# Another slot for some scores and value products of the attention, in the table that weaves it into the projections

### What does this kernel compute?

```python
def moba_mixer(h, w_qkv, q_gain, k_gain, w_o, pos):
    B, S, _ = h.shape
    q, k, v = jnp.split(h @ w_qkv, 3, axis=-1)
    q = rope(rms_norm(q.reshape(B, S, A_HEADS, A_HEAD_DIM), q_gain), pos)
    k = rope(rms_norm(k.reshape(B, S, A_HEADS, A_HEAD_DIM), k_gain), pos)
    v = v.reshape(B, S, A_HEADS, A_HEAD_DIM)
    o = moba_attention(q.transpose(0, 2, 1, 3), k.transpose(0, 2, 1, 3), v.transpose(0, 2, 1, 3))
    return o.transpose(0, 2, 1, 3).reshape(B, S, D_MODEL) @ w_o
...
# in moba_attention
s_own = jnp.einsum('bhqd,bhkd->bhqk', q_c, k_own, preferred_element_type=jnp.float32) * scale
s_own = jnp.where(kpos[None, :] <= qpos[:, None], s_own, NEG)
...
p = jax.nn.softmax(jnp.concatenate(scores, axis=-1), axis=-1).astype(v.dtype)
out = jnp.einsum('bhqk,bhkd->bhqd', p_parts[0], v_own)
```

### What was edited?

Two of the four rows of the table are changed. Entry h is the slot of head h. The scores (with their mask and exponentials) of heads 1, 4 and 5 stand one slot later, and so does their normalising, which follows S by one slot; of head 6 the entry of the scores is the same before and after. The value products of heads 0 to 3 and of head 6 stand one slot earlier. The transposes and the output copies keep their slots.

```diff
-S_AT = [14, 14, 16, 18, 20, 21, 23, 24]
+S_AT = [14, 15, 16, 18, 21, 22, 23, 24]
 P_AT = [16, 17, 18, 20, 23, 24, 25, 26]
-A_AT = [21, 22, 22, 23, 25, 26, 27, 27]
+A_AT = [20, 21, 21, 22, 25, 26, 26, 27]
 O_AT = [21, 22, 22, 23, 26, 27, None, None]
```

### What did one profiled run look like?

The page is one execution under the profiler, slowest core; times in us unless marked ns, Lnnn a source line. Parts: engine busy times, 40 slices in busy tenths (PEclk is TensorE's granted clock), DMA queues, the critical chain, the costliest instruction groups (busy, mean ns, idle before and its releaser), DMA issues.

```text
span 696.0 us, 8770 instructions
## 1 busy us (share of the span) xinstructions
PE 670.8 (96%) x3281; PEld 558.6 (80%) x3281; DVE 424.6 (61%) x456; ACT 326.9 (47%) x371; POOL 56.5 (8%) x51
## 2 busy tenths in 40 slices
PE   2997999999999999999999999999999999999998
PEld 2875877788888888888888778778888888888886
DVE  2899756677777534447984445535468777753430
ACT  3854565465555333435444554553355555533320
POOL 3396500000000000000000000000000000000000
PEclk9999999999999999999999999999999999999999
DMA  8964244746655555564556454454646665555600
GB/s 289 336 228 146 97 121 121 227 139 191 190 203 184 182 184 196 188 205 135 187 193 223 129 176 139 163 181 140 200 145 190 189 194 191 194 190 182 211 1 30
DMA packets 81468, 121.92 MB, mean 175 GB/s; under 512 B 2032, under 2 KB 43152, under 8 KB 81440
## 3 DMA queue, kind: packets, MB, share of 16 engines
q1 hardware_dynamic: 80736, 119.55, 52.9%
q0 software_dynamic: 496, 1.90, 1.0%
q10 hardware_dynamic: 208, 0.08, 0.0%
HBM read 120.47 MB, written 1.05 MB: 175 GB/s over the span
## 4 chain that ended last, share of the span: by engine, by line
PE 84%; DVE 8%; ACT 3%; issue 2%; DMA 2%; POOL 1%; SPq 0%; DVEq 0%; ACTq 0%
PE acc L462 22%; PE acc L422 16%; PE acc L424 16%; PE acc L423 16%; PE acc L465 11%; DVE lo L860 3%; ACT hi L648 2%; DMA x<-in_x 2%; POOL small L378 1%; PE scr L478 1%; DVE rot L922 1%; DVE small L908 1%; DVE h_both L869 1%; PE scr L595 1%; PE scr L607 0%
## 5 line engine op out<-in xcount | busy, mean ns | idle before, releaser
L860 DVE TENSOR_TENSOR lo<-raw,hi 128x2048 fp32r<-128x2048 f32 x112 | 257.4, 2300 | 139.7 <-ACT hi L648 139.3
L648 ACT ACTIVATE hi<-raw 128x2048 fp32r<-128x2048 f32 x112 | 214.4, 1916 | 133.8 <-PE acc L424 133.8
L462 PE MATMUL acc<-h_both,hi 128*128 128x512 f32 x640 | 226.5, 399 | 0.0
L465 PE MATMUL acc<-h_both,lo 128*128 128x256 f32 x640 | 179.7, 281 | 0.0
L462 PEld LDWEIGHTS acc<-h_both,hi 128*128 128x128 f32 x640 | 120.3, 188 | 29.9
L465 PEld LDWEIGHTS acc<-h_both,lo 128*128 128x128 f32 x640 | 120.9, 189 | 0.0
L422 PE MATMUL acc<-hi,aT_hi 128*128 128x512 f32 x256 | 99.7, 389 | 0.0
L423 PE MATMUL acc<-lo,aT_hi 128*128 128x512 f32 x256 | 99.6, 389 | 0.0
L424 PE MATMUL acc<-hi,aT_lo 128*128 128x512 f32 x256 | 99.6, 389 | 0.0
L422 PE MATMUL acc<-hi,h_both 128*128 128x512 f32 x224 | 92.5, 413 | 0.0
L424 PE MATMUL acc<-hi,h_both 128*128 128x512 f32 x224 | 88.4, 395 | 0.0
(11 more groups left out here) (112 smaller groups left out, 549.4 us busy)
## 6 DMA issues: line engine op xcount, KB each, us to landing
raw<-in_mlp_w SPq DMA_DIRECT2D x64, 1024.0 KB, 5.4
raw<-in_r_w_in SPq DMA_DIRECT2D x24, 1024.0 KB, 5.0
raw<-in_a_w_qkv SPq DMA_DIRECT2D x12, 1024.0 KB, 6.0
raw<-in_r_w_out SPq DMA_DIRECT2D x8, 1024.0 KB, 4.9
raw<-in_a_w_o SPq DMA_DIRECT2D x4, 1024.0 KB, 4.9
x<-in_x SPq DMA_DIRECT2D x2, 512.0 KB, 11.7
out_x<-x SPq DMA_DIRECT2D x4, 256.0 KB, 3.9
decay_sb<-in_decay POOLq DMA_DIRECT2D x1, 768.0 KB, 5.2
```

The source lines that it names most:

```text
L462: nc.tensor.matmul(bank, feat_view(hi, s)[:, kt, o * P:(o + 1) * P], h_both[:, kt, :, :].rearrange("p b t -> p (b t)"), start=kt == 0, sto ...
L465: m = nc.tensor.matmul(bank[:, 0:SEQ], feat_view(lo, s)[:, kt, o * P:(o + 1) * P], hT_hi[:, kt, :], start=False, stop=kt == KD - 1)
L648: nc.scalar.activation(hi[:, s, :], raw[:, s, :], ACT.Copy).then_inc(hi_ready, 1)
L860: nc.vector.tensor_tensor(lo[:, s, :], raw[:, s, :], hi[:, s, :].bitcast(F32), ALU.subtract).then_inc(lo_ready, 1)
```

### What were the times without the change?

| | us |
|---|---|
| time, median of 3 runs (692.86 to 694.67) | 694.58 |
| the profiled execution, its own time | 698.26 |
| its span in the trace | 696.0 |
| TensorE matmul busy (share of the span) | 670.8 (96%) |
| VectorE busy | 424.6 (61%) |
| ScalarE busy | 326.9 (47%) |
| GpSimd busy | 56.5 (8%) |

### Did it help?

The kernel now needs 0.57% more time.

The changed kernel takes 698.43 us (median of 7 runs, 697.38 to 700.81) against 694.58 us before (7 runs, 692.42 to 695.69). The ratio is 1.0057, 95% interval 1.0041 to 1.0072: slower by about 4.0 us.

A forecast was written before the change was run, and what follows sets the result against it. TensorE, 96% busy, sets the time. Of 4.8 us gone at head 1 most returns as waits; the output projection starts 0.5 us later, plus 0.4 us at head 6: about 0.9 us slower, 695.4 us, range 692.6 to 698.0.

The forecast's parts named there:

- The gain at the old wait: Between the scores of heads 0 and 1: the 3.09 us wait and about 1.7 us of low clock nearly all go, 4.8 us.
- The wait of head 1's transposes: Head 1's transposes wait some 2.5 us, its normalising now standing behind VectorE's residual pass of 2.28 us.
- the balance at head 1: At head 1: 4.8 us of old wait and slow clock gone, against some 2.5 us of new wait.
- a new fall: Risk outside the sum: a second fall of the clock after head 1's new wait, worth another 1.7 us.
- The later stretches: After the last transposes of rotated k: 2.8 us lost up to the output projection, 0.4 us behind it.
- The wait for the copy of v: Head 0's value product waits for v's second copy; ScalarE 1.3 us ahead, next half step only some 0.5 us earlier.
- The start of the output projection: Starts 0.5 us later: head 4's normalising behind another residual pass, head 5's exponentials ahead of head 3's output copy.
- The last wait of the output projection: The wait before 123.65 us hangs on head 7 and stays, although head 6 is done earlier.

### Why was the prediction right in direction and wrong in the place and size of the loss?

The main cause: head 1's scores one slot later put head 1's normalising behind a residual pass on VectorE, and TensorE waits 4.1 us for it and then works at the lower clock. With the normalising put back ahead of that pass, and all else as changed, the ratio to before falls from 1.0057 to 1.0019, so this one order is worth about 2.6 of the 4.0 us. With head 1's scores alone moved, the kernel was 0.32% slower (2.2 us); with everything but that move it was 0.26% slower (1.8 us). The traces agree on the place: from the scores of head 0 to the last transposes of rotated k, TensorE took 28.83 to 29.99 us in the three kernels with this order, 25.14 to 28.01 us in the four with head 1's scores in their old slot, and 26.09 us with the normalising put ahead. The granted clock over the whole execution was 0.995 to 0.998 in all seven timed executions of the changed kernel and in all ten with head 1's scores alone moved; with the normalising put ahead it was 1.000 in seven of ten (the kernel before, with its own fall at the old wait, has 0.995 to 1.000). That fits a fall of the clock behind the long wait in every execution and not in one trace alone, though these figures do not say where the clock fell.

- **The gain at the old wait: right.** The prediction said that the 3.09 us wait between the scores of heads 0 and 1 would go, with the clock fall behind it. Both went: the granted clock from 66 to 76 us is 1.00 where it was 0.83. That this comes back as new waits was also right.
- **The wait of head 1's transposes: place and cause right, size wrong.** It was put at 2.5 us and measured 4.10 us. The difference is the normalising itself: it was taken at its old 0.55 us, and took 2.38 us, because it now runs while GpSimd multiplies for the rotation (76.23 to 79.86 us). At 0.55 us about 2.3 us of wait would be left, an estimate from these two durations. With the normalising ahead of the residual pass it took 0.55 us at 74.09 us, before GpSimd started. The Trainium skill, "SBUF — State Buffer", section "Who interferes with whom", says that a VectorE operation in a two-port mode, which `tensor_scalar` can enter, and a GpSimd operation exclude each other, and that the one that starts first keeps the port. By that rule the trace agrees: 0.55 us alone and 2.38 us beside GpSimd. No run separates the place behind the pass from the meeting with GpSimd; both go when the normalising is put ahead.
- **The step that failed: the balance at head 1, and in it most of all the clock.** By the prediction's terms (4.8 us gone, 2.5 us of new wait) TensorE would reach the last transposes of rotated k 2.3 us earlier. Counted from the scores of head 0 it reached them 3.2 us later (29.99 us in place of 26.76). Of these 5.5 us, 1.6 are the wait of head 1's transposes, and 1.1 are a wait of 1.12 us at head 2's scores that was not foreseen. The largest term, 2.5 us, is the clock behind the new wait: the prediction counted the end of the old fall as a gain of 1.7 us, but left a new fall out of the sum and named it only as a risk, worth another 1.7 us. The clock was 0.50 from 80 to 86 us, and the way to head 2's transposes took 5.82 us in place of 3.35.
- **The later stretches lost less than forecast, so part of the direction is luck.** By the prediction's terms they would lose 2.8 us up to the output projection and 0.4 us behind it, and "slower" came from there. They lost 1.3 and 0.2 us in the trace. The loss stands mostly where a gain was forecast: 3.2 of the 4.75 us that the trace has up to the first addition to x (4.0 us in the timed runs).
- **The wait for the copy of v: cause right, its time not.** The value product of head 0 was to wait for the second copy of v, which ScalarE makes. The prediction had ScalarE 1.3 us ahead and the wait ending near 91.7 us. It ended at 94.7 us, with ScalarE held back by the lost time at head 1. Because TensorE was late as well, the wait was only 1.26 us; with head 1's scores left in their slot and all else as changed it is 1.99 us.
- **The start of the output projection: right in place and cause.** ScalarE was expected to meet the exponentials of head 5 ahead of head 3's output copy, and VectorE to normalise head 4 behind another residual pass, for about 1 us between the wait for v and the output projection. The waits of 0.21, 0.29 and 0.94 us are there, where the kernel before has one of 1.19 us. ScalarE's timeline of the changed kernel shows the order, exponentials first and then the copy:

```profile
108.92 0.49 ACT L714 ACTIVATE probs<-probs,small 128x128 f32<-128x128 f32 x1 [3.77 <-DVE small L952]
...
109.41 0.58 ACT L714 ACTIVATE probs<-probs,small 128x256 f32<-128x256 f32 x1
...
110.00 0.36 ACT L728 ACTIVATE oT_hi<-scr 128x256 fp32r<-128x256 f32 x1
```

- **The last wait of the output projection: right.** It was to stay although head 6 is done earlier, as it hangs on head 7. It is 0.93 us before and after.

In the traces the parts of the later moves don't add. Each one alone takes a wait away and brings one: the value products alone cut the wait before the output projection from 1.19 to 0.22 us and lengthen the one at v (1.98 for 1.07 us); the scores of heads 4 and 5 alone remove the 1.07 us wait and bring waits of 1.19 and 0.29 us. Alone, each costs about 0.35 us between the last transposes of k and the output projection. Together they cost 2.0 us there, because each keeps the wait that the other would have removed. The timed runs cannot show this: the products alone gave 1.0005 (0.9986 to 1.0023), the scores of heads 4 and 5 alone 1.0023 (1.0003 to 1.0043), and both together 1.0026 (1.0007 to 1.0044), and falls of the clock are in all three.

What stays open: how often the clock falls at each place of the later stretches. The share of the clock in the later 0.26% is read from single executions.

### What carries over to other kernels?

When an operation is moved by a slot in a table that all engines share, follow what moves with it on every engine, and what then runs beside it: here a pass of 0.55 us came behind one of 2.28 us and beside GpSimd's work, and the engine that sets the time waited for it. Price a new wait on TensorE with the slower matmuls behind it, not by its own length; whoever counts the end of an old fall of the clock as a gain must ask whether the new wait brings one. Two moves that each trade one wait for another are best tried together, since the gain of one may be the wait that the other brings.

### What did the runs show of the hardware?

- The same wait was followed by the lower clock for different times. With head 1's scores in their old slot TensorE idles about 3.1 us in four kernels, and the code is the same up to there. From the scores of head 1 to the next transposes, with the same twelve matmuls between, it took 5.10 us in two of them, 6.34 us in one (granted clock 0.59 from 66 to 70 us) and 3.49 us in one (granted clock 1.00). The Trainium skill, "TensorE: Matmul & The Clock Gate", section "What's actually happening", says that the same kernel can show different numbers of slow matmuls from run to run. By that rule the trace agrees.
- Waits of 1.99 us and 2.02 us at the same instruction, in two kernels, ended once at the full clock and once at a mean of 0.68 over 93 to 98 us. Behind waits of 1.19, 0.29 and 0.95 us close together, ahead of the output projection, the clock fell in both traces that have them (0.72 and 0.50 over 108 to 114 us); behind waits of 0.21, 0.29 and 0.94 us in the changed kernel it stayed at 1.00.
- VectorE and GpSimd held each other up in both directions. VectorE's normalising took 2.38 us beside GpSimd's products and 0.55 us alone, and its operation on only 128x4 took 1.25 us in place of 0.23. GpSimd's product took 2.42 us in place of 1.30 when it started during VectorE's residual pass, and 2.46 us with the normalising long done, so it was the residual pass that held it up.
- From the last transposes of k to the output projection, a wait cost TensorE about 0.2 us beyond its printed length. In seven of the eight traces the stretch took 14.0 us, plus the sum of its waits, plus 0.2 us for each, within 0.1 us; in the eighth the clock fell in it.
- The stretch around the MLP input stage took 132.5 or 134.2 us in the same code, with a granted clock of 1.00 in the first such stretch before (134.2 us) and after (132.5 us). Why was not examined.
